# Gated products by way of device memory, and a kept border row, in a convolutional FFN

## What was changed

The products `P` are stored to a device-memory array `p_s` with 4 DMAs a step, and come back to `PB` two chunks at a time with one DMA (one chunk each for the last two). In the first half, two DMAs a step keep the border row of `U` in `keep_s`; in the second half two DMAs a step load it to `U`, and part 8 of the up projection (with its input columns of `H2` and `HAL`) is left out. A row of `U` and `UT` has 562 elements in place of 561. The diff, without the lists of semaphores, the end of the stage before, and two further places where counts follow the new names:

```diff
@@ -91,7 +91,9 @@
     y_s = nc.dram_tensor("y_s", [8, 128, 4, 512], BF16, kind="Internal").ap()
     gate_s = nc.dram_tensor("gate_s", [8, 8, 128, 2, 512], F32, kind="Internal").ap()
     r_s = nc.dram_tensor("r_s", [8, 128, 4096], BF16, kind="Internal").ap()
-    h2_s = nc.dram_tensor("h2_s", [128, 8, 2112], BF16, kind="Internal").ap()
+    p_s = nc.dram_tensor("p_s", [22, 4, 32, 4, 512], BF16, kind="Internal").ap()
+    keep_s = nc.dram_tensor("keep_s", [22, 128, 2, 2, 32], BF16, kind="Internal").ap()
+    h2_s = nc.dram_tensor("h2_s", [128, 8, 2048], BF16, kind="Internal").ap()
     z1_s = nc.dram_tensor("z1_s", [32, 128, 512], BF16, kind="Internal").ap()
     x1_s = nc.dram_tensor("x1_s", [NTOK, D], F32, kind="Internal").ap()
 
@@ -1182,7 +1184,6 @@
     XSB = [al(f"XSB{i}", [128, D], F32) for i in range(2)]
     JUNKB = al("JUNKB", [128, D], BF16)
     HST = [al(f"HST{i}", [128, 8, 4, 128], BF16) for i in range(2)]
-    HAL = al("HAL", [128, 8, 64], BF16)
     x_q = x_d.rearrange("(q p) d -> q p d", p=128)
     x1_q = x1_s.rearrange("(rp cp i j) d -> i rp cp j d", rp=2, cp=2, i=32)
     NSTEP = 8 * NB
@@ -1297,8 +1298,6 @@
                         dst = H2[:, kc, 0:2048].rearrange("p (r c i j) -> p i r c j", r=2, c=2, i=16)[:, n]
                     else:
                         dst = HST[n // 4 % 2][:, kc].rearrange("p (r c) (i j) -> p i r c j", r=2, i=4)[:, n % 4]
-                    if n == 15:
-                        e.activation(out=HAL[:, kc, :].rearrange("p (c j) -> p c j", c=2), in_=pairs[:, 1], func=AF.Identity, bias=bc, scale=sc)
                     if n == 16:
                         e.activation(out=H2[:, kc, 2048:2112].rearrange("p (c j) -> p c j", c=2), in_=pairs[:, 0], func=AF.Identity, bias=bc, scale=sc)
                     ins = e.activation(out=dst, in_=pairs, func=AF.Identity, bias=bc, scale=sc)
@@ -1372,15 +1368,14 @@
             q.wait_ge(f"x1st{i}", 64 * len(range(i, 32, 6)))
         for i in range(2):
             q.wait_ge(f"hst{i}", 128)
-        q.wait_ge("hal", 16)
 
     stage(pe_b, act_b, dve_b, pool_b, sp_b)
     over("rows_in wo_in yb1 rb0 rb1 gg0 gg1 gg2 gg3 xq0 xq1 xq2 xq3 xq4 xq5 "
          "b_mm b_gt b_mg b_omm b_og b_x1 b_sum b_rms b_rcp b_xs b_tr b_ev")
 
-    PL = 17 * 33
+    PL = 17 * 33 + 1
     RGP = 4
-    need("h2_in w4 w5 w6 w7 u_pad u_mm u_act u_dve u_dma v_dg v_mm v_gelu v_p p_dma0 p_dma1 d_mm d_og d_x1 o_sum o_rms o_rcp o_out")
+    need("h2_in w4 w5 w6 w7 u_pad u_keep u_back u_mm u_act u_dve u_dma v_dg v_mm v_gelu v_p p_out0 p_out1 p_in p_in20 p_in21 d_mm d_og d_x1 o_sum o_rms o_rcp o_out")
     al = Alloc(g_off)
     DG = [al(f"DG{i}", [128, 64, 32], BF16) for i in range(3)]
     assert al.off <= DYN
@@ -1417,8 +1412,11 @@
     def down_banks(u):
         return [4 * (u % 2) + j for j in range(4)]
 
+    def u_parts(s):
+        return 9 if s < 22 else 8
+
     def u_use(s, k):
-        return 9 * s + k
+        return 9 * s + k if s < 22 else 9 * 22 + 8 * (s - 22) + k
 
     def u_done(q, use):
 
@@ -1434,16 +1432,15 @@
         bank = ps[use % 4]
         q.wait_ge("u_mm", use + 1)
         q.wait_ge("u_dma", 256 * s)
+        q.wait_ge("u_keep", 32 * min(s, 22))
         q.wait_ge("u_pad", 1 if half == 0 else 2)
         if k < 8:
             wi, ch = k // 4, k % 4
             rp, cp = ch // 2, ch % 2
-            dst = U[:, wi, 2 * (1 - rp) + 1 - cp, :].rearrange("p (i j) -> p i j", j=33)[:, rp:rp + 16, cp:cp + 32]
+            dst = U[:, wi, 2 * (1 - rp) + 1 - cp, 0:17 * 33].rearrange("p (i j) -> p i j", j=33)[:, rp:rp + 16, cp:cp + 32]
             return copy(dst, bank[:].rearrange("p (i j) -> p i j", j=32))
-        r = 16 if half == 0 else 0
-        pr = 1 if half == 0 else 0
         for cp in range(2):
-            dst = U[:, :, 2 * pr + 1 - cp, 33 * r + cp:33 * r + cp + 32]
+            dst = U[:, :, 3 - cp, 33 * 16 + cp:33 * 16 + cp + 32]
             ins = copy(dst, bank[:, 0:128].rearrange("p (w c j) -> p w c j", w=2, c=2)[:, :, cp, :])
         return ins
 
@@ -1459,7 +1456,7 @@
 
     for half_ in range(2):
         for i_ in range(22):
-            place(("up", half_, i_ // 2, i_ % 2), i_ % 4, ("u_mm", u_use(22 * half_ + 2 * (i_ // 2) + 1, 8) + 1))
+            place(("up", half_, i_ // 2, i_ % 2), i_ % 4, ("u_mm", u_use(22 * half_ + 2 * (i_ // 2) + 2, 0)))
         for i_ in range(48):
             u_, g_ = i_ // 6, i_ % 6
             place(("down", half_, u_, g_), (2, 3, 0, 1, 4, 5, 6, 7)[i_ % 8], ("d_mm", 22 * (8 * half_ + u_) + 4 * g_ + min(4, 22 - 4 * g_)))
@@ -1489,23 +1486,48 @@
             e.dma_start(out=WDP[slot][:, 0:nc_, :], in_=wd_s[u % 2][:, 4 * g:4 * g + nc_, :]).then_inc(*inc(f"w{slot}", 16))
 
         def turn_u(s):
-            for k in range(9):
+            for k in range(u_parts(s)):
                 u_done(q, u_use(s, k))
+            if s >= 22:
+                q.wait_ge("u_back", 32 * (s - 21))
             q.wait_ge("v_mm", 8 * (s - 1))
             if s == 22:
                 down_over(q)
             for g in range(4):
                 for p in range(4):
                     e.dma_start(out=UT[s % 2][32 * p:32 * p + 32, :, g, :], in_=U[32 * g:32 * g + 32, :, p, :]).then_inc(*inc("u_dma", 16))
-
-        def turn_p(s):
-            c = s % 22
+            if s < 22:
+                for cp in range(2):
+                    e.dma_start(out=keep_s[s][:, :, cp], in_=U[:, :, 1 - cp, 33 * 16 + cp:33 * 16 + cp + 32]).then_inc(*inc("u_keep", 16))
+
+        def turn_back(s):
+            q.wait_ge("u_keep", 32 * 22)
+            q.wait_ge("u_dma", 256 * s)
+            q.wait_ge("u_pad", 2)
+            for cp in range(2):
+                e.dma_start(out=U[:, :, 1 - cp, cp:cp + 32], in_=keep_s[s - 22][:, :, cp]).then_inc(*inc("u_back", 16))
+
+        def p_out(s):
+
+            half, c = s // 22, s % 22
             q.wait_ge("v_p", 4 * s + 4)
             if c == 0:
-                q.wait_ge("d_mm", 176 * (s // 22))
-            for g in range(4):
-                for p in range(4):
-                    e.dma_start(out=PB[32 * g:32 * g + 32, c, 512 * p:512 * p + 512], in_=P[s % 2][32 * p:32 * p + 32, g, :]).then_inc(*inc(f"p_dma{s % 2}", 16))
+                p_back_over(half - 1)
+            for p in range(4):
+                e.dma_start(out=p_s[c, :, :, p, :].rearrange("g c n -> c g n"), in_=P[s % 2][32 * p:32 * p + 32, :, :]).then_inc(*inc(f"p_out{s % 2}", 16))
+
+        def p_back_over(half):
+            q.wait_ge("p_in", 160 * (half + 1))
+            q.wait_ge("p_in20", 16 * (half + 1))
+            q.wait_ge("p_in21", 16 * (half + 1))
+
+        def p_in(half, c, n, name):
+            for i in range(c, c + n):
+                s = 22 * half + i
+                q.wait_ge(f"p_out{s % 2}", 64 * (s // 2 + 1))
+            if c == 0:
+                q.wait_ge("d_mm", 176 * half)
+            e.dma_start(out=PB[:, c:c + n, :], in_=p_s[c:c + n].rearrange("k g c p n -> (g c) k (p n)")).then_inc(*inc(name, 16))
 
         for half in range(2):
             for wi in range(2):
@@ -1517,25 +1539,33 @@
                     for wi in range(2):
                         if half == 1 or c > 1:
                             up_panel(half, c // 2 + 1, wi)
+                if s == 22:
+                    turn_back(s)
                 turn_u(s)
                 if c > 0:
-                    turn_p(s - 1)
+                    p_out(s - 1)
+                if 22 <= s < 43:
+                    turn_back(s + 1)
+                if c % 2 == 1 and c > 1:
+                    p_in(half, c - 3, 2, "p_in")
+            p_out(22 * half + 21)
+            p_in(half, 20, 1, "p_in20")
             for g in range(4):
                 down_panel(half, 0, g)
-            turn_p(22 * half + 21)
-            q.wait_ge("u_mm", u_use(22 * half + 21, 8) + 1)
+            p_in(half, 21, 1, "p_in21")
+            q.wait_ge("u_mm", u_use(22 * half + 22, 0))
             for u in range(8):
                 for g in range(4 if u == 0 else 0, 6):
                     down_panel(half, u, g)
                 if half == 0:
-                    e.dma_start(out=H2[:, u, :], in_=h2_s[:, u, :]).then_inc(*inc("h2_in", 16))
+                    e.dma_start(out=H2[:, u, 0:2048], in_=h2_s[:, u, :]).then_inc(*inc("h2_in", 16))
 
     def pe_g(q):
         e = q.e
 
         def up(s):
             half, c = s // 22, s % 22
-            for k in range(9):
+            for k in range(u_parts(s)):
                 use = u_use(s, k)
                 if use >= 4:
                     u_done(q, use - 4)
@@ -1565,7 +1595,7 @@
                     q.wait_ge("v_dg", 2 * s + wi + 1)
                     n = 4 * s + g - 2
                     q.wait_ge("v_gelu" if wi == 0 else "v_p", n + 1)
-                    ut = UT[s % 2][:, wi, g, :].rearrange("p (i j) -> p i j", j=33)
+                    ut = UT[s % 2][:, wi, g, 0:17 * 33].rearrange("p (i j) -> p i j", j=33)
                     for nb in range(4):
                         a, b = nb // 2, nb % 2
```

(19 more changed lines are left out.)

## The program it belongs to

```python
# BATCH 8, SEQ 4096, D_MODEL 1024, CTX_LEN 256, DEPTH 1, D_FF 2816, GRID_W 64 (the grid is 64 x 64)
def dwconv2d(u, w, bias):                       # 3x3, one filter for each channel
    y = lax.conv_general_dilated(u, w[:, :, None, :].astype(u.dtype), window_strides=(1, 1),
                                 padding="SAME", dimension_numbers=("NHWC", "HWIO", "NHWC"),
                                 feature_group_count=u.shape[-1])
    return y + bias

def conv_ffn(h, rows, w_up, conv_w, conv_b, w_down):
    b, n, _ = h.shape
    u = (h @ w_up).reshape(b, rows, n // rows, 2 * D_FF)
    u = dwconv2d(u, conv_w, conv_b).reshape(b, n, 2 * D_FF)
    gate, val = jnp.split(u, 2, axis=-1)
    return (jax.nn.gelu(gate) * val) @ w_down

# the block
x = x + g1 * merge_mixers(z_f, z_y, z_g, hf + hb, w_fourier[l], w_lru_out[l], w_o[l])
x = x + g2 * conv_ffn(modulate(x, norm2_g[l], sh2, sc2), rows, ffn_w_up[l], ffn_conv_w[l], ffn_conv_b[l], ffn_w_down[l])
return rms_norm(x, final_g)
```

## Baseline

| what | value |
|---|---|
| time, undisturbed run | 2718.23 us |
| the profiled execution's own time | 2726.61 us |
| its span, slowest core | 2725.1 us |
| span of the 8 cores | 2686.2 to 2725.1 us |
| TensorE matmul busy, share of the span | 2323.9 us, 85% |
| chain that ended last: SyncE's queue, TensorE | 25%, 19% |
| of it the issue of `UT<-U` (L1499), of `PB<-P` (L1508) | 15%, 9% |
| `UT<-U`: DMAs, KB each, us from issue to landing | 704, 70.1 KB, 2.1 |
| `PB<-P`: DMAs, KB each, us from issue to landing | 704, 32.0 KB, 1.8 |
| up matmuls (L1555), conv matmuls (L1572), busy | 648.6 us, 325.5 us |
| the FFN's up and conv of the first half, of the second | 1347 to 1866 us, 2038 to about 2545 us |

### One profiled run, no edit

How to read it: one execution, slowest core, us unless ns; L and a number is a source line. 1 busy time by engine, 2 the same in 40 slices (tenths; PEclk the granted TensorE clock), 3 DMA queues, 4 the chain that set the end, 5 groups by cost and what they waited for, 6 DMA issues and landing times.

```text
span 2725.1 us, 37078 instructions; the slowest of 8 cores (2686.2 to 2725.1 us)
## 1 busy us (share of the span) xinstructions
PE 2323.9 (85%) x11524; PEld 1087.1 (40%) x11736; DVE 1325.1 (49%) x1785; ACT 1164.4 (43%) x1951; POOL 622.8 (23%) x537
## 2 busy tenths in 40 slices
PE   0785589988898938999789999998998999999896
PEld 0442334434343414555344444443443444444342
DVE  0675758878888766777422222221442222222143
ACT  0764978888888942454412222220112222222011
POOL 0000022221211101223523333330223333333022
PEclk9997899999999969999899999999999999999998
DMA  9335299999565358888424343436863434343684
GB/s 174 135 127 168 78 180 150 165 159 141 118 120 111 93 157 291 272 268 269 139 65 104 90 105 90 105 90 213 285 205 80 105 90 105 91 104 91 204 271 146
DMA packets 297167, 405.63 MB, mean 149 GB/s; under 512 B 72048, under 2 KB 220400, under 8 KB 296720
## 3 DMA queue, kind: packets, MB, share of 16 engines
q1 hardware_dynamic: 222592, 300.40, 38.0%
q0 software_dynamic: 74384, 102.85, 21.2%
HBM read 285.23 MB, written 114.96 MB: 147 GB/s over the span
## 4 chain that ended last, share of the span: by engine, by line
SPq 25%; PE 19%; issue 3%; DMA 2%; DVE 1%; ACT 0%; POOL 0%; DVEq 0%; ACTq 0%; POOLq 0%
SPq L1499 15%; PE ps L1593 11%; SPq L1508 9%; PE ps L1555 7%; DMA UT<-U 1%; PE ps L1572 1%; SPq L1477 1%; ACT U L1619 0%; DMA rgn<-wd_s 0%; POOL out L1735 0%; SPq L33 0%; DVE DT L1670 0%; DVE U L1660 0%; DVE XR L1682 0%; ACT L1647 0%
## 5 line engine op out<-in xcount | busy, mean ns | idle before, releaser
L1555 PE MATMUL ps<-H,rgn 128*128 128x512 bf16 (+1 forms) x3435 | 648.6, 347 | 70.9 <-ACT U L1619 34.7
L1555 PEld LDWEIGHTS ps<-H,rgn 128*128 128x128 bf16 x3520 | 304.2, 99 | 431.3 <-issue 108.1
L1720 POOL TENSOR_TENSOR DG<-I,FCQ 128x2048 bf16<-128x2048 bf16 x88 | 316.8, 3621 | 676.3 <-PE ps L1572 671.8
L1660 DVE CAST U<-ps 128x512 bf16<-128x512 f32 (+1 forms) x220 | 126.0, 597 | 564.2 <-PE ps L1555 311.6
L1619 ACT ACTIVATE U<-ps 128x512 bf16<-128x512 f32 (+1 forms) x220 | 110.2, 524 | 599.9 <-PE ps L1555 310.6
L1572 PE MATMUL ps<-UT,DG 128*128 128x512 bf16 x1408 | 325.5, 389 | 12.7 <-DMA UT<-U 12.4
L1701 DVE SCALAR_TENSOR_TENSOR P<-ps,FBQ,GTG 128x512 bf16<-128x512 f32 x176 | 132.1, 751 | 221.4 <-PE ps L1572 210.5
L1572 PEld LDWEIGHTS ps<-UT,DG 128*128 128x128 bf16 x1408 | 134.5, 98 | 183.5 <-issue 21.0
L1647 ACT ACTIVATE GTG<-ps,FBQ 128x512 f32<-128x512 f32 x176 | 120.9, 687 | 192.2 <-DVE P L1701 133.6
L1593 PE MATMUL ps<-rgn,PB 128*128 128x512 bf16 x690 | 155.7, 384 | 9.4 <-DMA rgn<-wd_s 8.8
L1593 PE MATMUL ps<-wdh,PB 128*128 128x512 bf16 x688 | 153.1, 379 | 0.8
(11 more groups left out here) (175 smaller groups left out, 3323.4 us busy)
## 6 DMA issues: line engine op xcount, KB each, us to landing
UT<-U SPq DMA_DIRECT2D x704, 70.1 KB, 2.1
gate_s<-GR SPq DMA_DIRECT2D x128, 256.0 KB, 6.4
GG<-gate_s SPq DMA_DIRECT2D x64, 512.0 KB, 5.6
rgn<-wu_s SPq DMA_DIRECT2D x44, 512.0 KB, 5.0
PB<-P SPq DMA_DIRECT2D x704, 32.0 KB, 1.8
rgn<-wd_s SPq DMA_DIRECT2D x40, 512.0 KB, 6.6
wdh<-wd_s SPq DMA_DIRECT2D x40, 512.0 KB, 7.1
XA<-x SPq DMA_DIRECT2D x8, 2048.0 KB, 9.4
```

The source lines that it names most:

```text
L1555: ins = e.matmul(o, lhsT=w[:, kc, (c % 2) * 128:(c % 2) * 128 + 128], rhs=rhs, start=kc == 0, stop=kc == 7)
L1660: return e.tensor_copy(out=dst, in_=src)
L1720: e.tensor_tensor(out=DG[d % 3][:], in0=I32[:].unsqueeze(1).broadcast_to([128, 64, 32]), in1=FCQ[:, 2 * (s % 22) + wi, :].unsqueeze(2).bro ...
```

## Forecast, written ahead of the run

SyncE's issue was taken to set the conv-FFN step, one to two microseconds over TensorE. 44 us (later half) + 6 (first half) - 8 (down projections) = 42 us, from an undisturbed 2718 to 2678 us, range 2640 to 2725.

## Timing with the edit

The kernel now needs 0.51% less time.

The changed kernel took 2708.17 us (median of 11 runs), the kernel before 2720.56 us. The ratio is 0.9949, with a 95% interval of 0.9931 to 0.9967: a gain of half a per cent, about 14 us. Both medians hold two or three runs in which the cores of one die ran at a lower clock; the ratio leaves them out. The profiled execution of the changed kernel took 2702.09 us, its slowest core 2700.5 us.

A forecast was written before the change was run, and what follows sets the result against it.

The forecast's parts named there:

- the later half's step after: Conv-FFN up and conv stages, later half: with SyncE freed and border matmuls gone, a step falls to about 21.1 us.
- the size of the step before: Conv-FFN up and conv stages: SyncE sets the step, read as 23.4 us between U turns, against TensorE's 21.5 us.
- 22 x 2 = 44 us: Later half of the conv-FFN: 22 steps, each 2 us shorter, win 44 us.
- the border matmuls' share: Later half's up projection: border matmuls left out, about 0.6 us a step.
- The border store: First half: evictions wait for this store, issued behind the 16 turns; 1.3 us of issue and a landing of small pieces.
- The forecast for the first half: Up and conv steps of the first half: 0.3 us won a step, 6 us in all, with the border wait against it.
- had read one microsecond: First-half step: slack of one microsecond between the first eviction and the matmuls that need its bank.
- The start of the down projection: Down projection's panels, issued behind the last P store: their 5.37 us wait grows about 4 us, twice, 8 us back.
- The strongest way to the other side: Border store lands 3 us late in 21 steps, 1 MB loads delay turns: costs 60 us, giving 2735 us.

## Afterwards

### Why the prediction was wrong

Forecast was 2678 us, 42 us or 1.5% below the kernel before; measured was a gain of half a per cent, about 14 us (ratio 0.9949). The direction and the mechanisms named were right, and the time forecast for the later half's step after, 21.1 us, came close to the measured 21.20. The step that failed is the size of the step before: about 2 us over the step after, where the runs show 1.16. The sum was three times too large.

**The main cause of the measured outcome.** Before the change the queue of SyncE, which issues every turn and panel, held the step of the up and conv stages at a mean of 22.35 us, only 0.9 us over TensorE's own 21.45. With P going through device memory by 4 stores and half a load a step, in place of 16 turns, and the border row computed as before, the step fell to 21.45 and 21.59 us, TensorE had no idle time in the stretches read, and the FFN took 1315.9 us in place of 1336.4. This is the whole gain, and more than the measured one, though nearly 12 us of it are already given back at the start of the down projections. Keeping the border row then cost 7.7 us net on top (1315.9 to 1323.6): its two stores a step added 14.7 us from the first to the last conv group of the first half (442.5 to 457.2 us), and the matmuls left out won 6.6 us in the later half (444.8 to 438.3 us).

**The step before was sized wrong.** The prediction said that SyncE sets the step "by one to two microseconds" and took 2 us a step for the later half, 22 x 2 = 44 us. The only distance it read was one of 23.4 us between two turns of U, on the slowest core. The mean step of the later half was 22.36 us over the eight cores; the step after, forecast as 21.1, was 21.20. So the later half won 21.8 us, half of the 44. This is the step of the argument that failed; the other errors are small beside it.

The distance of 23.4 us was of the longer of two kinds. In every second step SyncE issues two weight panels ahead of the turns of U. In the trace of the kernel before:

```profile
1526.99 10.91 SPq L1499 DMA_DIRECT2D UT<-U  x16
...
1571.58 1.29 SPq L1477 DMA_DIRECT2D rgn<-wu_s  x2
1573.44 10.34 SPq L1499 DMA_DIRECT2D UT<-U  x16
1583.89 11.24 SPq L1508 DMA_DIRECT2D PB<-P  x16
1595.68 10.24 SPq L1499 DMA_DIRECT2D UT<-U  x16
```

With the panels the turns start 23.36 us apart (1550.08 to 1573.44), then without them 22.24 us (to 1595.68). Single ones scatter: the distance before these two, without panels, was 23.09 us (1526.99 to 1550.08). Over the later half of all cores the steps with panels took 23.06 us and the others 21.66, 0.1 to 0.2 over TensorE's own; with the products through memory alone the two kinds were 21.67 and 21.50 us. So the queue cost time mainly in every second step, and the steps' mean is what a relief changes. Single steps ran between 21.4 and 25.5 us on the slowest core. Two sums from numbers that the prediction had would have told it: TensorE was idle 6.8 us of 150, which is 1.0 us a step, and SyncE's issue, 10.24 + 11.05 us and 0.65 for one panel a step, makes 21.9 us, 0.4 over TensorE's 21.5. What relief could win was one microsecond a step and the border matmuls' share, for which 0.6 us was forecast and about 0.4 measured (21.59 to 21.20).

**The border store was seen, and about rightly sized in sum.** The forecast for the first half was 6 us won, 0.3 us a step; measured were 3.6 us, 0.17 a step. The relief of SyncE gave 0.9 us a step, and the border store took 0.73 of it back. The forecast does not give these two terms, only their difference. If the relief is its 2 us less the 0.6 of the border matmuls, 1.4 us, the store's cost must have been put at 1.1 us; both would be too large, and that the difference came near is in part luck. The prediction counted both the store's issue, 1.3 us, and the landing of small pieces. The runs tell them apart: with the two stores issued ahead of the turns, the landing hidden and the issue kept, the step was 22.46 us in place of 22.18; with the issue on GpSimd's queue and the same bytes stored, 21.48 us. The cost is the 1.26 us of issue in the loop that runs from the last eviction of a step over the turns of the single-buffered U to the first eviction of the next. Of 1.26 us, 0.73 came through to the step, so that loop had about half a microsecond of slack once TensorE set the step (an estimate from these two numbers); the prediction had read one microsecond, off a single step of the kernel before.

**The start of the down projection.** The forecast was 4 us a half, 8 us in all, because the first weight panels are now issued behind the last P store. Measured were 6.4 and 5.6 us, 12.0 in all. With those panels alone moved ahead of that store, the stretch from the last conv group to the down projection fell from 19.3 and 19.0 us to 10.0 and 9.4, the FFN took 1307.7 us in place of 1323.6, and the ratio was 0.9885. The mechanism was right, its size was put a third too low. The wait of the slowest core before, 5.37 us, was also longer than the cores' mean, 3.8 and 4.0 us.

**The strongest way to the other side did not come.** It had the border store landing 3 us late and the 1 MB loads of P delaying the turns of U. With the products through memory alone, loads included, the step was TensorE's own, and the turns landed in 2.1 us as before. The border store landed 1.9 us behind its issue, and all it cost was 0.73 us a step.

**That issue time was the limiter of the step before** was argued from the queue's 10.24 us for the turns of U and 11.05 us for those of P. The kernel that keeps the border row but still turns P with 16 DMAs shows it: 1.3 us more on SyncE each step, and both halves were slower, 24.02 and 24.20 us a step, ratio 1.0255, although the later half computes less. The border part is a loss on SyncE's queue in either surrounding and a gain, of 7.1 us on the cores' mean (1315.9 to 1308.8, on two chips), once its store is issued elsewhere. No run has both repairs, the panels ahead of the last P store and the border store on GpSimd's queue.

The sum again, with measured sizes: 21.8 us in the later half and 3.6 in the first, less 12.0 at the down projections and about half a microsecond elsewhere, is 12.8 us of the FFN's 1336.4, which agrees with 0.9949 of 2720.56, about 14 us.

### What to carry to other kernels

When one queue issues everything, count its issue time per step against the engine's work and take the mean step over many steps and all cores, since a step that issues more than its neighbours stands for itself alone; what a relief can win is only the distance to the next limit, here 0.9 us of 22.35. A small transfer that was added to save compute has to be counted at its issue cost in the loop where it stands, and the same store on an idle engine's queue can be free. When a store that must wait is put into an in-order queue, look at what stands behind it: here the next stage's weight panels, worth 16 us in two places.

### What the runs showed of the hardware

SyncE's issue of a DMA took 0.64 us for turns of 70 KB (16 in 10.24 us), 0.50 us for stores of 128 KB (4 in 1.99 us), 0.65 us for weight panels of 512 KB (2 in 1.29 us) and 0.38 us for a load of 1024 KB whose landing took 5.9 us. In these rows the number of DMAs and not their bytes set the queue's time, and the largest was the cheapest. Nothing here tells why the large load was the cheapest to issue.

TensorE did 512 columns in about 0.22 us (49 matmuls in 10.74 us) with all eight cores at work and a granted clock of 1.00 in the stretch, its level of 2.4 GHz.
